# Input, output and up-projection groups of an fp32 decoder trunk computed token-major and turned within SBUF

## The diff under test

Eight groups of the input projection (q, k and the first gate group, kind `"q"`), output groups 0 and 1 and the first up-projection group of both layers run as `token_unit`. VectorE transposes each result from PSUM into SBUF, sixteen DMAs on the sync queue move its quarters within SBUF, with no DRAM between, and VectorE scales it (or adds it to `x`) from there. The copies and adds of the two halves of these groups go, and neighbouring duties (squares, inverses, gates, the hi and lo parts of `h`) are placed anew.

```diff
-    GROUPS = [(0, "n"), (1024, "f"), (2048, "t"), (512, "f"), (1536, "f"), (2560, "t"),
-              (3072, "f"), (4096, "f"), (5120, "t"), (3584, "f"), (4608, "f"), (5632, "t"),
-              (6144, "f"), (6656, "f")]
+    GROUPS = [(0, "n"), (1024, "q"), (2048, "t"), (512, "q"), (1536, "q"), (2560, "t"),
+              (3072, "q"), (4096, "q"), (5120, "t"), (3584, "q"), (4608, "q"), (5632, "t"),
+              (6144, "q"), (6656, "f")]
...
+    ACC_OUT = [sum(2 if GROUPS[a[0]][1] in "nq" else 1 for a in ACCS[:i + 1]) for i in range(len(ACCS))]
+    QUAD_GROUPS = [G for G, (_, kind) in enumerate(GROUPS) if kind == "q"]
...
+        turned_v = yv[:, :, :].rearrange("p q e -> p (q e)")
+        quads_v = yg[:, :, :].rearrange("p q e -> p (q e)")
+
+        turned_m = qb[0][:, :, :].rearrange("p q e -> p (q e)")
+        quads_m = qb[1][:, :, :].rearrange("p q e -> p (q e)")
...
+            def move_quads(n):
+
+                for k, G in enumerate(QUAD_GROUPS):
+                    if n == 4 * G + 8:
+                        sp.wait_ge(rows_turned, k + 1)
+                        for b in range(4):
+                            for q in range(4):
+                                sp.dma_start(quads_u[q * TURN:(q + 1) * TURN, b * S:(b + 1) * S],
+                                             turned_u[b * TURN:(b + 1) * TURN, q * S:(q + 1) * S]).then_inc(quad_there[b], 16)
+
             win = tiles(w_in[0])
             for n in range(U_OUT):
                 c, kind = GROUPS[n // 4]
+                move_quads(n)
...
+                if n in (8, 12):
+                    sp.wait_ge(m_turned, n // 4 - 1)
+                    for b in range(4):
+                        for q in range(4):
+                            sp.dma_start(quads_m[q * TURN:(q + 1) * TURN, b * S:(b + 1) * S],
+                                         turned_m[b * TURN:(b + 1) * TURN, q * S:(q + 1) * S]).then_inc(m_in[b], 16)
+                move_quads(U_OUT + n)
...
+                up_units(0)
+                sp.wait_ge(evacuated, G_UP[l] + 1)
+                for b in range(4):
+                    for q in range(4):
+                        sp.dma_start(quads_v[q * TURN:(q + 1) * TURN, b * S:(b + 1) * S],
+                                     turned_v[b * TURN:(b + 1) * TURN, q * S:(q + 1) * S]).then_inc(v_there[b], 16)
+                with sp.Fori(1, PAIRS) as i:
+                    up_units(i)
...
+                    if i >= 2 and ACCS[i - 2][0] in QUAD_GROUPS:
+                        pe.wait_ge(rows_turned, QUAD_GROUPS.index(ACCS[i - 2][0]) + 1)
+                    elif i >= 2:
                         pe.wait_ge(evacuated, ACC_OUT[i - 2])
-                if GROUPS[G][1] == "t":
+                if GROUPS[G][1] in "tq":
...
-                    wide_unit(U_OUT + 4 * g + j, 0, wide_bank(G), j == 0, j == 3, lambda kt: mixed[:, KT * j + kt, :],
-                              mixed_tile if g == 0 else None, opening(j) if g else None)
+                    if g < 2:
+                        token_unit(U_OUT + 4 * g + j, ps[:, wide_bank(G):wide_bank(G) + 2, :], j == 0, j == 3, j,
+                                   mixed_tile if g == 0 else None, mixed)
+                    else:
+                        wide_unit(U_OUT + 4 * g + j, 0, wide_bank(G), j == 0, j == 3, lambda kt: mixed[:, KT * j + kt, :],
+                                  None, opening(j))
...
-                            if first and gt == 0:
-                                wide_unit(U_UP[l] + j, 0, wide_bank(G), j == 0, j == UP_UNITS - 1,
-                                          lambda kt: h[:, KT * j + kt, :], split)
-                            else:
-                                token_unit(U_UP[l] + 4 * gt + j, ps[:, wide_bank(G):wide_bank(G) + 2, :], j == 0,
-                                           j == UP_UNITS - 1, j, base=i * (8 * KT))
+                            token_unit(U_UP[l] + 4 * gt + j, ps[:, wide_bank(G):wide_bank(G) + 2, :], j == 0,
+                                       j == UP_UNITS - 1, j, split if first and gt == 0 else None, base=i * (8 * KT))
...
+                spread = n in (8, 12, 13)
+                if spread:
+                    g = n // 4 - 2 if n < 13 else 2
...
-            def first_half(l):
-
-                sc_e.wait_ge(w_used, KT * (U_UP[l] + 4))
-                sc_e.wait_ge(y2, l * 8 * PAIRS)
-                b = wide_bank(G_UP[l])
-                a_.activation(u[:, :, :], ps[:, b:b + 4, 0:S], ACT.Copy).then_inc(sum_a, 1)
...
+            def turn_rows(G):
+
+                ve.wait_ge(w_used, KT * (4 * G + 4))
+                rows = acc_banks(ACC_AT[4 * G]).rearrange("p t (m q f) -> p q (t m) f", m=4, q=4)
+                ve.transpose(turned_u.rearrange("p (q k s) -> p q k s", q=4, k=8), rows).then_inc(rows_turned, 1)
+
+            def scale_quads(G, ts=range(2)):
+
+                for b in range(4):
+                    ve.wait_ge(quad_there[b], 64 * (QUAD_GROUPS.index(G) + 1))
+                ve.wait_ge(rstd_ready, 1)
+                if G == 12:
+                    ve.wait_ge(biased, 8)
+                dst = gate[:, 0:4, :] if G == 12 else (qb, kb)[G % 3][G // 3 % 2][:, :, :]
+                for t in ts:
+                    quads = quads_u.rearrange("p (b t m s) -> p t m b s", b=4, t=2, m=4)[:, t]
+                    r = rstd[:, t * P:(t + 1) * P].rearrange("p (b s) -> p b s", b=4).unsqueeze(1).to_broadcast([P, 4, 4, TURN])
+                    out = mirrored(dst)[:, :, t, :] if G == 3 else dst[:, :, t * P:(t + 1) * P]
+                    ve.tensor_tensor(out.rearrange("p m (b s) -> p m b s", b=4), quads, r, ALU.mult).then_inc(evacuated, 1)
...
+            def turn_mixed(g):
+
+                ve.wait_ge(w_used, KT * (U_OUT + 4 * (g + 1)))
+                b = wide_bank(G_OUT + g)
+                rows = ps[:, b:b + 2, :].rearrange("p t (m q f) -> p q (t m) f", m=4, q=4)
+                ve.transpose(turned_m.rearrange("p (q k s) -> p q k s", q=4, k=8), rows).then_inc(m_turned, 1)
+
+            def add_turned_mixed(g, t):
+
+                for q in range(4):
+                    ve.wait_ge(m_in[q], 64 * (g + 1))
+                quads = quads_m.rearrange("p (b t m s) -> p t m b s", b=4, t=2, m=4)[:, t]
+                xs = x[:, 4 * g:4 * g + 4, t * P:(t + 1) * P].rearrange("p m (b s) -> p m b s", b=4)
+                ve.tensor_tensor(xs, quads, xs, ALU.add).then_inc(evacuated if t else m_first, 1)
...
+                    if n == 5 and kt == 2:
+                        add_squares(0, 1)
+                    if n == 6 and kt == 0:
+                        add_squares(0, 2)
+                    if n == 6 and kt == 2:
+                        add_squares(0, 3)
                     if n == 8:
                         invert(0, kt)
                     if n == 9 and kt == 0:
                         scale_first()
-                    if n == 9 and kt == 1:
-                        take_out(ACC_END[7])
+                    if n % 4 == 3 and (n - 7) // 4 in QUAD_GROUPS and n != 47 and kt in (1, 2):
+                        scale_quads((n - 7) // 4, [kt - 1])
...
+                if n == 46:
+                    scale_quads(10)
+                if n - 1 in ACC_END and n > 4:
+                    if (n - 1) // 4 in QUAD_GROUPS:
+                        turn_rows((n - 1) // 4)
+                    else:
+                        take_out(ACC_END[n - 1])
...
+                    if n in (9, 13, 14):
+                        h_lo_group(1, n // 4 - 2 if n < 14 else 2, 1, [kt])
+                    if n in (7, 11) and kt < 2:
+                        add_turned_mixed(n // 4 - 1, kt)
+                    if n == 13 and kt == 1:
+                        add_squares(1, 1)
+                    if n == 0 and kt in (0, 1):
+                        invert_part(7, kt)
+                    if n == 0 and kt == 2:
                         norm_ret(7)
+                    if n == 0 and kt == 3:
+                        mix_ret(4)
...
+                if n in (4, 8):
+                    turn_mixed(g)
+                if n == 12:
+                    add_mixed(2)
...
+            def turn_first(l):
+
+                ve.wait_ge(w_used, KT * (U_UP[l] + 4))
+                if l:
+                    ve.wait_ge(act_hi, PAIRS)
                 b = wide_bank(G_UP[l])
-                ve.wait_ge(sum_a, l + 1)
-                ve.tensor_tensor(u[:, :, :], u[:, :, :], ps[:, b:b + 4, S:2 * S], ALU.add).then_inc(evacuated, 1)
-
-            def up_scale(l):
-
-                ve.wait_ge(evacuated, G_UP[l] + 1)
-                ve.tensor_tensor(u[:, :, :], u[:, :, :], rstd_4, ALU.mult).then_inc(u_ready, 1)
+                rows = ps[:, b:b + 2, :].rearrange("p t (m q f) -> p q (t m) f", m=4, q=4)
+                ve.transpose(turned_v.rearrange("p (q k s) -> p q k s", q=4, k=8), rows).then_inc(evacuated, 1)
+
+            def scale_first_up(l, t):
+
+                if t == 0:
+                    for b in range(4):
```

(132 more changed lines are left out.)

## The computation

```python
def parallel_mixer(h, w_in, w_out, ...):                  # layer 0
    proj = jnp.einsum('bsd,de->bse', h, w_in)             # 2048 -> 7168
    aq, ak, av, rq, rk, rv, rg = jnp.split(proj, offs, axis=-1)
    a_out = diff_attention(aq, ak, av, rel_bias, lam, subln, lam_init)
    r_out = retention(rq, rk, rv, rg)                     # rotary q, k; silu(rg) gate
    mixed = jnp.concatenate([a_out, r_out], axis=-1)
    return jnp.einsum('bse,ed->bsd', mixed, w_out)        # 2048 -> 2048

def conv_ffn(h, w_up, conv_w, conv_b, w_down):            # after each mixer
    u = jnp.einsum('bsd,df->bsf', h, w_up)                # 2048 -> 2 x 5632
    # causal depthwise conv of width 3 over tokens, then split in val, gate
    return jnp.einsum('bsf,fd->bsd', jax.nn.silu(gate) * val, w_down)

def reference(x, ...):
    for l in range(2):
        h = rms_norm(x, mix_norm[l])
        x = x + (parallel_mixer(h, ...) if l == 0 else pool_mixer(h, ...))
        x = x + conv_ffn(rms_norm(x, ffn_norm[l]), ...)
    return rms_norm(x, final_norm)
```

## Baseline

| | before |
|---|---|
| median of 3 runs | 1923.4 us (1922.78 to 1923.66) |
| profiled execution, its own time | 1923.24 us |
| span of its trace | 1921.4 us |
| TensorE matmul busy | 1906.7 us, 99% |
| TensorE weight load busy | 1604.3 us, 83% |
| VectorE busy | 1414.7 us, 74% |
| ScalarE busy | 1074.1 us, 56% |
| granted TensorE clock | 0.998 |
| HBM read, written | 383.85 MB, 24.13 MB |

### Its profile

How to read it: one execution, slowest core, us unless ns; L and a number is a source line. 1 busy time by engine, 2 the same in 40 slices (tenths; PEclk the granted TensorE clock), 3 DMA queues, 4 the chain that set the end, 5 groups by cost and what they waited for, 6 DMA issues and landing times.

```text
span 1921.4 us, 27823 instructions
## 1 busy us (share of the span) xinstructions
PE 1906.7 (99%) x9206; PEld 1604.3 (83%) x9206; DVE 1414.7 (74%) x2285; ACT 1074.1 (56%) x1806; POOL 49.8 (3%) x54
## 2 busy tenths in 40 slices
PE   8999999999999999999999999999999999999998
PEld 8888888888888888888888888888888888888887
DVE  6667886867777777787766677777777877766665
ACT  6555554656555555555544556555555655555544
POOL 0002240000000000000000000000000000000000
PEclk9999999999999999999999999999999999999999
DMA  9655555555777777887665555677778777755653
GB/s 330 198 165 165 180 172 170 183 196 186 233 248 244 245 234 231 247 247 222 219 206 190 195 176 176 213 235 232 249 244 244 237 231 247 246 185 189 211 187 109
DMA packets 235443, 408.98 MB, mean 213 GB/s; under 512 B 9923, under 2 KB 73964, under 8 KB 235372
## 3 DMA queue, kind: packets, MB, share of 16 engines
q1 hardware_dynamic: 203388, 362.34, 58.5%
q10 hardware_dynamic: 31984, 45.68, 8.0%
HBM read 383.85 MB, written 24.13 MB: 212 GB/s over the span
## 4 chain that ended last, share of the span: by engine, by line
PE 99%; DVE 0%; DMA 0%; ACT 0%; DVEq 0%; issue 0%
PE ps L529 24%; PE ps L531 24%; PE ps L532 24%; PE ps L402 9%; PE ps L492 7%; PE ps L406 4%; PE ps L496 3%; PE ps L510 0%; PE ps L512 0%; PE ps L516 0%; PE ps L696 0%; PE ps L698 0%; PE ps L561 0%; PE ps L614 0%; PE ps L628 0%; PE ps L601 0%
## 5 line engine op out<-in xcount | busy, mean ns | idle before, releaser
L770 ACT ACTIVATE hi<-raw 128x512 fp32r<-128x512 f32 x1352 | 841.6, 630 | 781.9 <-PE ps L532 569.7
L1169 DVE TENSOR_TENSOR lo<-raw,hi 128x512 fp32r<-128x512 f32 x1360 | 925.6, 698 | 478.3 <-ACT hi L770 466.5
L529 PE MATMUL ps<-hi,h 128*128 128x512 f32 x1504 | 587.3, 390 | 0.0
L532 PE MATMUL ps<-hi,h 128*128 128x512 f32 x1504 | 585.3, 389 | 0.0
L531 PE MATMUL ps<-lo,h 128*128 128x512 f32 x1504 | 585.2, 389 | 0.0
L529 PEld LDWEIGHTS ps<-hi,h 128*128 128x128 f32 x1504 | 282.3, 188 | 61.8 <-DVE lo L1169 4.0
L532 PEld LDWEIGHTS ps<-hi,h 128*128 128x128 f32 x1504 | 282.3, 188 | 59.2
L531 PEld LDWEIGHTS ps<-lo,h 128*128 128x128 f32 x1504 | 282.3, 188 | 57.6
L529 PE MATMUL ps<-hi,act 128*128 128x512 f32 x528 | 205.6, 389 | 0.0
L532 PE MATMUL ps<-hi,act 128*128 128x512 f32 x528 | 205.4, 389 | 0.0
L531 PE MATMUL ps<-lo,act 128*128 128x512 f32 x528 | 205.4, 389 | 0.0
(11 more groups left out here) (202 smaller groups left out, 1404.4 us busy)
## 6 DMA issues: line engine op xcount, KB each, us to landing
raw<-in_w_up SPq DMA_DIRECT2D x176, 1024.0 KB, 5.7
raw<-in_w_down SPq DMA_DIRECT2D x88, 1024.0 KB, 5.1
raw<-in_w_in SPq DMA_DIRECT2D x54, 1024.0 KB, 5.2
turned_rows<-sqt ACTq DMA_DIRECT2D x42, 512.0 KB, 5.9
sqacc<-turned_rows ACTq DMA_DIRECT2D x168, 128.0 KB, 6.4
raw<-in_w_out SPq DMA_DIRECT2D x16, 1024.0 KB, 5.0
raw<-in_pool_w SPq DMA_DIRECT2D x4, 1024.0 KB, 5.3
raw<-in_w_in SPq DMA_DIRECT2D x8, 256.0 KB, 4.8
```

The costliest lines, as they stand in the source:

```text
L529: pe.matmul(acc[:, t, :], xh, hi[:, kt, :], start=first and kt == 0, stop=False, skip_group_check=True)
L532: mm = pe.matmul(acc[:, t, :], xl, hi[:, kt, :], start=False, stop=last and kt == KT - 1, skip_group_check=True)
L770: a_.activation(hi[:, kt, :], raw[:, slot, kt, :], ACT.Copy).then_inc(hi_done, 1)
L1169: ve.tensor_tensor(lo[:, kt, :], raw[:, slot, kt, :], hi[:, kt, :].bitcast(F32), ALU.subtract).then_inc(lo_done, 1)
```

## On the chip

Run time stayed within half a per cent, down by 0.19%.

The kernel takes 1920.03 us (median of 20 runs, 1918.94 to 1921.24) against 1923.51 us (20 runs, 1922.66 to 1925.37): ratio 0.9981, 95% interval 0.9975 to 0.9988, 3.5 us or 0.18% faster. The prediction was 1917.2 us. The profiled execution has a span of 1918.5 us against 1921.4 us.

A forecast was written before the change was run, and what follows sets the result against it. The prediction took TensorE's instruction stream to bound the kernel. Fewer instructions take 6.4 us off the kernel before, against at most some tenths of a us of waits: likeliest 1917.2 us, range 1915.3 to 1920.0.

The forecast's parts named there:

- What bounds the kernel: Wherever the change acts, TensorE was said to bound the kernel: 99% of the chain that ended last is its back-to-back matmuls.
- The term of the sum: In the converted units, six instructions for eight take 0.033 us off each of 192 k-tiles: 6.4 us, all on the path.
- At most some tenths of a us of waits: New waits opening in TensorE's instruction stream were expected to cost at most some tenths of a us.
- VectorE's load for a group: Two adds and two scalings give way to one transpose of 1.24 us and two scalings: same load within 0.2 us.
- the landing time of the moves: Pieces, 0.5 MB a group, have two to three units of 5.5 us before scaling; over DRAM they landed in 6.4 us.
- The named way to the other side: Sync queue's moves or VectorE's transpose hold split weights back about 1 us at each of 12 groups: about 1929 us.
- the named end of the range: The slow end of the time forecast for the whole kernel, 1920.0 us.
- faster: The whole kernel gaining over 0.2%, chance 0.87; within 0.2% had 0.10 and slower by over 0.2% had 0.03.

## Review

### Why the prediction was right in direction and too large in size

**Main cause.** The kernel became 3.5 us faster (1923.51 to 1920.03 us) because 48 units (512 by 512 weights each, in four k-tiles) send six matmuls for a k-tile where they sent eight, over the same 3,072 columns. That gives 5.5 us in the trace, and 2.3 us of new waits take part of it back. With the six turned into eight again and everything else of the change kept, a converted unit went from 5.44 back to 5.57 us, and the kernel lost its gain (ratio to the kernel before 1.0009, interval 1.0000 to 1.0019).

**What bounds the kernel: right.** TensorE had 99% of the chain that ended last before and 98% after, and its timeline shows only changes of rate and two new waits.

**The term of the sum: right mechanism, somewhat too large.** The prediction took 0.033 us off each of 192 k-tiles, 6.4 us. The converted stretches gave 5.5 us, 0.029 us per k-tile. A plain converted unit gave 0.13 us (5.57 to 5.44), but one with small attention or retention matmuls ahead of its first k-tile only about 0.09 us (6.89 to 6.80). The rates had been read where no such matmuls stood; why the gain is smaller beside them is open.

**"At most some tenths of a us of waits": this step failed.** The new waits are 2.09 us before the 38th input unit and 0.23 us before the 49th. The prediction had weighed VectorE's load for a group (about equal) and the landing time of the moves (early enough for TensorE), and stopped there. It had not asked what else waits for the keys. The 16 moves of the first retention key buffer occupy the sync queue for 10.0 us and have landed at 214.6 us, and the program scales the keys in the next place that it has for it: VectorE is done with them at 218 us and not at 205. For this buffer VectorE did not wait for the moves; for the second it waited 1.54 us. GpSimd's rotary phase (it rotates the keys by position), released by the scaling, slides 13 us later. There it runs beside a head's mixing on VectorE, whose two operations take 1.90 us together in place of 0.87, and beside splits of the weights of 0.85 to 1.21 us in place of 0.69. Together they hold the first k-tile of this unit back by 2.0 us. The kernel before had its split done 0.43 us before TensorE was free for it, so TensorE stands.

That GpSimd's work does this, and not VectorE's longer queue, is shown from both sides. With the key rotation cut to 8 of 256 tokens and nothing moved, both waits went, but for 0.08 us; the kernel took 1917.97 us (1917.22 to 1918.39) beside 1925.54 us of the kernel before on that chip, ratio 0.9963 where the full rotation has 0.9981. The two intervals just overlap (0.9949 to 0.9977, 0.9975 to 0.9988), but the trace is 2.5 us shorter from the end of the fourth unit on. With the rotation delayed in the kernel before, which has no moves within SBUF, the same unit waited 1.8 us; the time of that kernel does not show it (ratio 1.0007, interval 0.9997 to 1.0016). With the rotation delayed further in the changed kernel, this unit's wait went, but 2.0 us came back at the next two units, beside the next head's mixing, and the trace from the end of the fourth unit on kept its length (1887.40 against 1887.43 us).

The Trainium skill, "GPSIMD Engine Reference", section 1 (Specifications), says that GpSimd's SBUF interfaces are shared with VectorE and that contention is with VectorE instructions that have two SBUF inputs or run in a two-port mode. The trace agrees: the mixing (1.90 us in place of 0.87) and the splits (up to 1.26 us in place of 0.69 in the changed kernel), which read two tensors from SBUF, are slowed; the value scaling, which reads PSUM, takes 1.40 us and the reciprocal of one tensor 1.74 to 1.75 us, beside GpSimd's work and without it.

**The named way to the other side: it did not happen.** The prediction named as its risk that the sync queue, busy with 16 moves, or the transpose holds the split weights back by 1 us at each of 12 groups. Between 30 and 500 us ScalarE did wait for a weight load at six places (7.3 us in all, none in the kernel before), but the load was never late enough to stop TensorE. The long row of issues did its harm by another path, through the keys, at two units.

**The number.** 1923.5 less 5.5 for the converted units plus 2.3 for the waits is 1920.3 us, measured 1920.03. The forecast 1917.2 was 2.8 us low: 0.9 us from the gain of the units and the rest from the waits, less the tenths allowed for them. The result is 0.03 us above the named end of the range, 1920.0, which was reckoned from 1923.4 us for the kernel before, 0.1 us less than it measured beside the change. That the direction holds is the gain of the units; that the time is still at the edge of the range is luck, as nothing in the prediction bounded the waits at 2.3 us. The change is 0.18%, just under the 0.2% that "faster" was to mean, which the prediction had given a chance of 0.87.

### What to carry to other kernels

When TensorE runs without waits, fewer and wider matmuls over the same columns are worth their per-instruction cost, which is read from start distances in two stretches of one trace, one of them with the kernel's small matmuls in it. A result that arrives later but in time for TensorE may release another engine in a worse place: follow everyone who waits for it, GpSimd above all, beside whose work VectorE operations with two SBUF inputs took up to twice their time here. Where VectorE feeds TensorE with less than half a microsecond to spare, a delay that GpSimd causes there is paid but for that half microsecond, and moving GpSimd's work to the next crowded place only moves the wait.

### What the runs showed of the hardware

- Sixteen moves of 32 KB within SBUF cost the issuing queue 10.0 to 11.1 us, 0.63 us or more each, and each landed 1.8 us (median) after its issue. On ScalarE's queue a move of 128 KB from DRAM landed 5.9 us (median) after its issue. A small move landed sooner; the sixteen together were slow because their issues stood in a row.
- A matmul of 512 columns followed the next at 0.2267 us. At 2.4 GHz, which the granted clock of 0.998 means, 512 columns are 0.2133 us, so 13 ns belong to the instruction. Two of 512 and two of 256 took 0.696 us, 0.640 for their columns and 14 ns for each. In this kernel, with a 128 by 128 weight load for every matmul, two instructions fewer gave 0.033 us per k-tile where no small matmuls stood (a unit of four went from 5.57 to 5.44 us).
- The Trainium skill, "TensorE: Matmul & The Clock Gate", section "Back-to-back issue gap", puts an isolated matmul's gap at the column time plus 2.5 ns, and a sustained stream with weight loads at about 131 ns for 512 columns. This case's stream, with a weight load for every matmul, shows neither: 226.7 ns for 512 columns, 13 to 14 ns above the column time, and the measurement decides. By the page's 2.5 ns, as an estimate, the change would have been worth about 1 us, 192 times two instructions of 2.5 ns.
- Among the unchanged first four units, the executions profiled here took 30.4 to 31.4 us, a scatter of 1 us between executions that no kernel's edit accounts for.
